# Decay exponents of a state-space mixer: the subtraction moved from ScalarE to VectorE

**Profile.** The page is one execution under the profiler, slowest core; times in us unless marked ns, Lnnn a source line. Parts: engine busy times, 40 slices in busy tenths (PEclk is TensorE's granted clock), DMA queues, the critical chain, the costliest instruction groups (busy, mean ns, idle before and its releaser), DMA issues.

```text
span 3506.8 us, 47599 instructions
## 1 busy us (share of the span) xinstructions
PE 3466.6 (99%) x19963; PEld 2910.8 (83%) x19963; DVE 1484.2 (42%) x2653; ACT 579.3 (17%) x1466; POOL 44.6 (1%) x82
## 2 busy tenths in 40 slices
PE   9999999999999999999999999999999999999999
PEld 8888888888888998888878877877778888888788
DVE  1426631335367452513335626424333356363343
ACT  1012200011011101011000115311120001252111
POOL 1000000000000000000000000000000000000000
PEclk9999999999999999999999999999999999999999
DMA  6443343543543203644425443333344364433432
GB/s 209 144 145 120 107 153 125 150 139 102 156 140 124 73 3 121 219 139 144 144 77 188 143 124 121 97 120 108 134 143 154 91 191 144 130 123 97 144 121 72
DMA packets 436015, 454.29 MB, mean 130 GB/s; under 512 B 25211, under 2 KB 412720, under 8 KB 435280
## 3 DMA queue, kind: packets, MB, share of 16 engines
q1 hardware_dynamic: 433408, 444.68, 40.1%
q0 software_dynamic: 2096, 5.19, 0.4%
q10 hardware_dynamic: 320, 1.70, 0.1%
HBM read 449.45 MB, written 2.10 MB: 129 GB/s over the span
## 4 chain that ended last, share of the span: by engine, by line
PE 97%; DVE 1%; ACT 1%; DVEq 0%; issue 0%; POOL 0%; DMA 0%; ACTq 0%; POOLq 0%
PE bank L1824 32%; PE bank L279 18%; PE bank L376 10%; PE bank L1935 9%; PE bank L410 5%; PE bank L308 3%; PE bank L1999 3%; PE bank L1493 3%; PE bank L1053 3%; PE bank L292 2%; PE bank L1908 1%; PE bank L1986 1%; PE bank L1958 1%; PE bank L1861 0%; PE bank L439 0%; PE bank L578 0%
## 5 line engine op out<-in xcount | busy, mean ns | idle before, releaser
L1824 PE MATMUL bank<-xnT,ring 128*128 128x272 f32 (+2 forms) x4992 | 1133.8, 389 | 0.0
L1824 PEld LDWEIGHTS bank<-xnT,ring 128*128 128x128 f32 (+1 forms) x4992 | 941.2, 189 | 178.3 <-issue 0.7
L279 PE MATMUL bank<-xnT,ring 128*128 128x272 f32 (+1 forms) x2816 | 633.2, 388 | 1.6 <-ACT wk L803 1.0
L279 PEld LDWEIGHTS bank<-xnT,ring 128*128 128x128 f32 x2816 | 534.7, 190 | 99.7 <-issue 3.3
L376 PE MATMUL bank<-xnT,ring 128*128 128x256 f32 x1536 | 342.6, 382 | 0.7 <-ACT wk L1227 0.7
L376 PEld LDWEIGHTS bank<-xnT,ring 128*128 128x128 f32 x1536 | 289.7, 190 | 40.9 <-ACT wk L1227 1.1
L1935 PE MATMUL bank<-G,ring 128*128 128x272 f32 (+1 forms) x1024 | 243.4, 391 | 0.0
L1935 PEld LDWEIGHTS bank<-G,ring 128*128 128x128 f32 x1024 | 192.7, 191 | 36.3 <-issue 3.6
L410 PE MATMUL bank<-G,ring 128*128 128x256 f32 x768 | 166.3, 379 | 0.0
L410 PEld LDWEIGHTS bank<-G,ring 128*128 128x128 f32 x768 | 145.8, 190 | 19.9
L459 DVE RECIPROCAL G<-G 128x272 f32<-128x272 f32 (+3 forms) x25 | 149.4, 5977 | 1.8
(11 more groups left out here) (537 smaller groups left out, 2924.1 us busy)
## 6 DMA issues: line engine op xcount, KB each, us to landing
ring<-in_w_in SPq DMA_DIRECT2D x156, 2048.0 KB, 8.3
ring<-in_w_out SPq DMA_DIRECT2D x32, 2048.0 KB, 8.7
ring<-in_w_br SPq DMA_DIRECT2D x12, 2048.0 KB, 8.4
ring<-in_w_out SPq DMA_DIRECT2D x16, 1024.0 KB, 11.3
G<-in_x POOLq DMA_DIRECT2D x2, 1024.0 KB, 9.2
wk<-in_pool_w POOLq DMA_DIRECT2D x2, 1024.0 KB, 9.4
ring<-in_w_in SPq DMA_DIRECT2D x4, 512.0 KB, 5.5
out<-G SPq DMA_DIRECT2D x8, 256.0 KB, 2.2
```

What stands on the lines that cost most here:

```text
L279: mm = pe.matmul(bank[j][:, first:T], ring[:, s, k, j * P:(j + 1) * P], rhs[:, k, first:T], start=(k == 0), stop=(k == KT - 1))
L1824: mm = pe.matmul(out_, ring[:, s, k, c:c + m], xnT[:, k, first:T], start=(k == 0), stop=(k == KT - 1))
```

**Timings so far.**

| | before |
|---|---|
| median of 3 runs | 3501.62 us (3499.78 to 3508.61) |
| profiled execution | 3508.61 us, span 3506.8 us |
| TensorE matmul busy | 3466.6 us (99%) |
| VectorE busy | 1484.2 us (42%) |
| ScalarE busy | 579.3 us (17%) |
| chain that ended last | PE 97%, DVE 1%, ACT 1% |
| granted TensorE clock, mean | 0.994 |

**Reference program.**

```python
dt = jax.nn.softplus(dt_raw + dt_bias)
a = -jnp.exp(a_log)
da = dt * a
cs = jnp.cumsum(da, axis=-1)
lm = segsum_exp(da)                      # exp(cs[t] - cs[s]) for s <= t, else 0
cb = jnp.einsum('bclgn,bcsgn->bcgls', cm, bm)
y_diag = jnp.einsum('bcgrls,bcsgrp->bclgrp', cb[:, :, :, None] * lm, xdt)
...
y = y + d_skip[:, None] * xs
yg = rmsnorm_per_group(y * silu(z)) * norm_w
```

**Change tried.** Before, ScalarE made each piece of the exponent as Relu(cols - steps), with the column of the head as bias, and then exp of its negative; one semaphore step covered both heads, given right behind the spread. After, VectorE makes each piece as min(steps - cols, 0) in one instruction with two operations, and ScalarE only the exp. There is a semaphore step for each head. The spread for the next pair now stands behind the rotation, and the pieces stand ahead of the multiplies with the scores, behind the copy of the scores at the start of a group. The spread for the first pair stands ahead of the copies of the columns.

```diff
@@ layers_act
                     for pair in range(8):
-                        wait("b2_in")
-                        for hh, d in enumerate(decay):
-                            h = 16 * half + 2 * pair + hh
-                            for a, n, at, p0, p1 in decay_pieces(m0):
-                                act.activation(d[0:n, at:at + p1 - p0], steps_at[hh][0:n, p0:p1], ACT.Relu,
-                                               bias=cols2[0:n, 3 + a, h:h + 1], scale=-1.0)
-                            act.drain()
-                            act.activation(d[:, m0:416], d[:, m0:416], ACT.Exp, scale=-1.0)
-                            act.activation(d[0:16, 416:L_END], d[0:16, 416:L_END], ACT.Exp, scale=-1.0)
+                        for d in decay:
+                            wait("b2_in")
+                            act.activation(d[:, m0:416], d[:, m0:416], ACT.Exp)
+                            act.activation(d[0:16, 416:L_END], d[0:16, 416:L_END], ACT.Exp)
                             done()
@@ layers_dve, spread_steps
                         v.stream_shuffle(steps_at[hh][:, m0:T], cs_two[:, 0, m0:T], [2 * j + hh] * 32)
-                    to("b2_in")
+                    v.drain()
@@ layers_dve
                 if layer == 0:
                     wait("rope_in", 16)
+                spread_steps(0)
                 b = full()
...
                 v.drain()
-                spread_steps(0)
                 for half in range(2):
...
                         for pair in range(4):
                             for hh in range(2):
+                                h, d, b = 8 * gr + 2 * pair + hh, decay[hh], steps_at[hh]
+                                for a, (i, part) in enumerate(COLS):
+                                    t0, n = TT[i]
+                                    p0, p1 = max(t0, m0, PARTS[part][0]), PARTS[part][1]
+                                    if p1 <= p0:
+                                        continue
+                                    at = SSD_AT[i] + p0 - t0
+                                    v.tensor_scalar(d[0:n, at:at + p1 - p0], b[0:n, p0:p1],
+                                                    cols2[0:n, 3 + a, h:h + 1], 0.0, ALU.subtract, ALU.min)
+                                to("b2_in")
+                            for hh in range(2):
                                 d = decay[hh]
                                 wait("b2_act")
                                 v.tensor_tensor(d[0:16, 416:L_END], d[0:16, 416:L_END], cb[0:16, 416:L_END], ALU.mult)
                                 v.tensor_tensor(d[:, m0:416], d[:, m0:416], cb[:, m0:416], ALU.mult)
                                 to("b2_pe")
-                            if 4 * gr + pair + 1 < 16:
-                                spread_steps(4 * gr + pair + 1)
...
                             rope(j)
+                            if j + 1 < 16:
+                                spread_steps(j + 1)
```

More of the change, by code:

```diff
@@ L1686, in vec2 @@
             return pv[:, PVC2[name] + at:PVC2[name] + at + n]
[L1688 to L1696, removed]
         def layers_load(sp):
```

**Estimate beforehand.** TensorE was taken to set the end, with 97% of the chain of waits. Terms of 18, 5 and 9 us summed to 32 us, all on TensorE's path, for a forecast of 3532 us, range 3515 to 3548.

**Outcome.** Change in run time: +0.93%.

The changed kernel takes 3538.61 us (median of 4 runs, 3536.61 to 3540.29), the kernel before 3505.11 us in the runs beside it. The ratio is 1.0093, with a 95% interval of 1.0081 to 1.0105: 28 to 37 us slower. The profiled execution took 3534.39 us, its span is 3532.6 us, its mean granted clock 0.997. All 28 executions of the changed kernel lie between 3530.70 and 3544.28 us, with a median of 3537.2.

What follows compares the result with a forecast made beforehand.

Steps and rivals of the forecast that it cites:

- about half a microsecond is spare: Loop between pairs: VectorE's last multiply ends at 2122.65, TensorE starts the products at 2123.20, so only about 0.5 us is spare.
- The step of VectorE's chain: From the rotation's end at 2119.32, spreads, pieces and multiplies in series put the products near 2124.4, 1.2 us later.
- 16 steps with the GpSimd add: Steps between pairs: 1.2 us each minus 0.05, as the second layer's are shorter; 18 us in all.
- 8 without: Steps between pairs without the GpSimd add that doubles one rotation multiply: 0.65 us each, 5 us in all.
- 8 starts of layers, halves and groups of pairs: Scores' copy (about 1.4 us) joins the chain, but TensorE has more own work: 1.1 us each, 9 in all.
- let the Exp hide under the second head's pieces: In VectorE's series: the first Exp (0.71 us) hides under the second head's six pieces (1.27 us with a drain).
- The strongest way to the other side: Pieces pipeline at half price, spare half microsecond and lighter ScalarE absorb the rest; time stays 3502 us; same 0.07.

**Why the prediction was right.**

**The main cause.** Between one pair's products and the next VectorE works a serial chain, with TensorE's projection (7.60 us in the first layer) beside it. It had about 0.4 us to spare. The change lengthened it, by the spread of two rows (1.01 us with a drain) that moved out of a wait, and by the pieces of the exponents (2.41 us a pair) that ScalarE had made while VectorE rotated. All 32 products now wait for VectorE, 31.7 us in all, and the two state-space stages, one in each layer, grew from 289.6 to 323.5 us, 33.9 us, against 33 us of the kernel (3505.11 to 3538.61, ratio 1.0093).

**The bound: about half a microsecond is spare, the rest reaches the end.** Right, and the spare time was a little less. In the step from the third to the fourth pair VectorE's chain, from the start of the products to the end of the last multiply, grew from 7.91 to 9.42 us, by 1.51, and the step from 8.46 to 9.60, by 1.14. So 0.37 us were spare: of the 0.55 us between the last multiply and the products before, 0.18 are the way from VectorE to TensorE, which stands in the changed kernel as well. The 16 steps whose rotation runs beside a GpSimd add grew by 1.21 us in the mean. With the spread put back into the wait ahead of the sum, the steps without that add were at 8.46 us again in the first layer and the kernel 9.5 us over the one before (ratio 1.0027).

**The step of VectorE's chain.** The prediction laid the spreads (0.93), both heads' pieces (1.17 and 1.27) and two multiplies (0.78 each) behind the end of the rotation, 5.1 us up to the products. The profile after has 5.04 us from the rotation's end to the products. In part the small misses cancel: the spreads took 1.01, the pieces 2.41 instead of 2.44, the multiplies 1.44 instead of 1.56, and the way to TensorE 0.18, where the terms, which add up to 4.93, leave 0.15 without a name. A piece 128 wide was put at 0.29 us and took 0.281, one 16 wide at 0.22 and took 0.216 to 0.230. These came from an operation of the same kind elsewhere in the kernel, with a column as its scalar.

**The sum.** All three terms were sized right: 16 steps with the GpSimd add, 18 us forecast and 19.4 measured; 8 without, 5 and 5.2; 8 starts of layers, halves and groups of pairs, 9 and 9.3. Part of the excess in the first is two steps of 10.01 and 9.96 us where the others of that layer take 9.59 to 9.73. VectorE stands idle for 0.47 us ahead of a multiply in each, longer than the Exp explains. The kernel before has four such breaks, of 0.36 to 0.45 us, in the two stages, and none lengthened a step there, as the chain had room. What they are was not settled. Together 32 forecast and 33.9 measured; the forecast time was 3532 us (3515 to 3548), the measured one 3538.6, of which 3.5 us are the kernel before itself, 3505.1 in these runs and 3501.6 in those that the forecast started from.

**That VectorE's load, and not ScalarE's handshake, is what counts.** The prediction let the Exp hide under the second head's pieces. The runs bear it out: with the pieces moved ahead of the rotation, so that the Exp had more than a microsecond of room, the steps did not change (0.33 us over those of before, against 0.30 with the spread put back alone). With the pieces made in two instructions a head instead of six (from the wrong rows, which leaves the right exponents out), and each wait and semaphore kept, the kernel was 5.3 us over the one before (3510.1 us, ratio 1.0015).

**The strongest way to the other side** was that the pieces cost half and the spare time takes up the rest. The run with two instructions for six is that case: 5 us over the kernel before and not 33. In the changed kernel the pieces had their full price. An instruction took 281 ns for 128 columns and 436 for 416, so most of the time of a short one is a part that does not grow with its columns, and six of them a head pay it six times. The Trainium skill, VectorE: DVE Perf Modes, section "The TRN2 errata — SBUF-src ops pay a fixed extra latency per instruction", says that a large tile pays this once and many small tiles pay it each; these two numbers agree.

**What the prediction did not split.** The change has two parts that lengthen the same chain, the place of the spread and the pieces on VectorE. With the spread put back ahead of the sum, 9.5 of the 33 us stay; with the pieces also made ahead of the rotation, and so ahead of the scaling of the values at the start of a half, 3.5 stay (ratio 1.0010). The intervals of these two overlap, but the starts of the second halves (the step to the ninth pair of a layer), back from 15.28 and 14.88 us to 14.32 and 13.78, show the gain in the profile. With the spread moved behind the rotation alone and the pieces left on ScalarE the loss is 68 us. So the move of the pieces was a gain for the order that the change chose, and a loss for the order of before.

**What to carry to other kernels.**

The busy shares spoke for the change: ScalarE gave up 92 us, VectorE took 66, and both were below half busy (17% and 42%). What counted was the one chain that has to fit under one tile of TensorE's work. Draw that chain from the timeline, with its spare time, before moving work from one engine to the other; here work that had run on a second engine at the same time came back at its full price when it was put in series. And look for the place where the loaded engine waits anyway: the spread cost nothing in the 1.21 us ahead of the sum, and about 0.9 of its 1.01 us behind the rotation (steps 1.21 us longer instead of 0.30).

**What the runs showed of the hardware.**

- A VectorE instruction beside the GpSimd add of two SBUF tiles takes 0.89 to 1.02 us instead of 0.41 to 0.43 (the multiply by the sines, which starts 0.03 to 0.12 us behind the add of 0.76 us). Where it started 0.40 to 0.47 us behind the add it took only 0.53 to 0.65 us. In all of these it ended 1.00 to 1.05 us after the add began, so the extra time depends on where it meets the add. With the pieces in its place the delay went over to them: 2.85 us instead of 2.29 for the twelve. The Trainium skill, SBUF — State Buffer, section "Who interferes with whom", says that a VectorE instruction with two SBUF inputs contends with a GpSimd instruction that reads SBUF, and that operations with a scalar can contend too, where they enter a two-port mode. Both kinds, the multiply of two tiles and the pieces, were delayed here.
- Dips of the granted clock fall elsewhere in each execution. In the kernel with the pieces ahead of the rotation both starts of a layer ran at a mean of 0.88 and were some 1.1 us longer than before the change, while the changed kernel had 1.00 there. A difference of about a microsecond between single stretches of two profiles needs the clock beside it.
